# The last weight unit of a mixture-of-experts kernel: one 128-row transfer a half, or 80 rows in one and 48 in six

## The diff under test

Each half of the last unit is issued in seven transfers in place of one: rows 0 to 79 in one, and rows 80 to 127 in six of eight rows each, where the rows of one transfer lie six partitions apart (80, 86, ..., 122; then 81, 87, ..., 123; and so on). Bytes and places are the same. All seven count on the half's semaphore, and TensorE waits for 7 x 16 in place of 16.

```diff
+        SPREAD, APART = 80, 6
...
                     if (e, u) == (E - 1, UNITS - 1):
                         rows = w_down[e, BANK:2 * BANK, :].rearrange("(p c) n -> p c n", c=4)
                         for b in range(2):
-                            sp.dma_start(unit_at(start, u)[:, b * GU:(b + 1) * GU],
-                                         rows[:, 2 * b:2 * b + 2, :].rearrange("p c n -> p (c n)")
-                                         ).then_inc(last_in[b], 16)
+                            place = unit_at(start, u)[:, b * GU:(b + 1) * GU]
+                            src = rows[:, 2 * b:2 * b + 2, :].rearrange("p c n -> p (c n)")
+                            sp.dma_start(place[0:SPREAD], src[0:SPREAD]).then_inc(last_in[b], 16)
+                            for p in range(SPREAD, SPREAD + APART):
+                                sp.dma_start(place[p:P:APART], src[p:P:APART]).then_inc(last_in[b], 16)
...
                             if f % 2 == 0:
-                                pe.wait_ge(last_in[f // 2 - 2], 16)
+                                pe.wait_ge(last_in[f // 2 - 2], 16 * (1 + APART))
```

## The computation

```python
def clamped_swiglu_expert(xb, w_gu, b_gu, w_down, b_down):
    gu = xb @ w_gu + b_gu
    gate = jnp.minimum(gu[..., :D_EXPERT], SWIGLU_LIMIT)
    up = jnp.clip(gu[..., D_EXPERT:], -SWIGLU_LIMIT, SWIGLU_LIMIT)
    glu = gate * jax.nn.sigmoid(gate * SWIGLU_ALPHA)
    return ((up + 1) * glu) @ w_down + b_down
...
    x = x + g2 * rms_norm(moe(modulate(rms_norm(x, norm_g[i, 2]), sh2, sc2), *moe_w), norm_g[i, 3])
```

## Baseline

| what | value |
|---|---|
| time, median of 3 (lowest to highest) | 1193.46 us (1191.01 to 1194.05) |
| the profiled execution: time, span | 1192.71 us, 1190.2 us |
| TensorE matmuls busy | 988.3 us, 83% |
| VectorE, ScalarE busy | 275.0 us, 251.9 us |
| moved by the DMA engines | 456.68 MB, mean 384 GB/s |
| chain that ended last: DMA, TensorE, VectorE | 50%, 43%, 3% |

### Its profile

One profiled execution on the slowest core, in us unless ns is written; L12 is line 12 of the kernel. 1 busy time (PEld: TensorE's weight loads), 2 busy tenths in 40 slices (PEclk: granted clock), 3 DMA queues, 4 the chain that ended last, 5 costly groups with the idle time before them and its releaser, 6 DMA issues.

```text
span 1190.2 us, 23177 instructions
## 1 busy us (share of the span) xinstructions
PE 988.3 (83%) x9446; PEld 460.3 (39%) x9446; DVE 275.0 (23%) x703; ACT 251.9 (21%) x495; POOL 67.7 (6%) x96
## 2 busy tenths in 40 slices
PE   7999999989966799999857856777998779866666
PEld 5887754544421244444322322232443224322223
DVE  1488564251100011111100100010111011100002
ACT  2531264232211122222211211121222112211112
POOL 0122046310000000000000000000000000000000
PEclk9999999999988899999988988898999799988889
DMA  9996883899999955999999999999999999999996
GB/s 357 397 357 221 207 309 141 298 389 427 428 427 427 429 223 221 429 426 426 429 425 428 428 426 427 429 425 428 429 426 428 426 428 409 428 427 427 429 426 279
DMA packets 48059, 456.68 MB, mean 384 GB/s; under 512 B 6100, under 2 KB 8148, under 8 KB 22424
## 3 DMA queue, kind: packets, MB, share of 16 engines
q1 hardware_dynamic: 42824, 437.19, 88.7%
q0 software_dynamic: 5168, 18.48, 4.4%
HBM read 453.56 MB, written 2.10 MB: 383 GB/s over the span
## 4 chain that ended last, share of the span: by engine, by line
DMA 50%; PE 43%; DVE 3%; ACT 1%; issue 1%; SPq 1%; DVEq 0%; POOL 0%; ACTq 0%
DMA warena<-in_w_down 23%; DMA parena<-in_w_down 23%; PE psum L903 14%; PE psum L950 8%; PE psum L708 6%; DMA work<-in_w_down 2%; PE psum L594 2%; PE psum L851 2%; PE psum L837 2%; PE psum L680 1%; PE psum L725 1%; PE psum L796 1%; DMA warena<-in_w_ada_first 1%; PE psum L927 1%; PE psum L651 1%
## 5 line engine op out<-in xcount | busy, mean ns | idle before, releaser
L903 PE MATMUL psum<-warena,work 128*32 128x512 f32 x1712 | 232.9, 679 | 76.6 <-DMA warena<-in_w_gu 76.6
L903 PE MATMUL psum<-parena,work 128*32 128x512 f32 x1040 | 144.6, 685 | 48.5 <-DMA parena<-in_w_gu 48.5
L1490 DVE TENSOR_SCALAR work<-psum 128x256 f32<-128x256 f32 x47 | 20.0, 425 | 642.6 <-PE psum L903 642.6
L903 PEld LDWEIGHTS psum<-warena,work 128*32 128x32 f32 x1712 | 57.6, 115 | 231.8 <-issue 127.5
L1169 ACT ACTIVATE work<-work 128x256 f32<-128x256 f32 x47 | 19.6, 416 | 500.5 <-DVE work L1490 500.5
L950 PE MATMUL psum<-warena,work 128*32 128x256 f32 x1664 | 102.1, 382 | 17.3 <-DMA warena<-in_w_down 10.0
L903 PEld LDWEIGHTS psum<-parena,work 128*32 128x32 f32 x1040 | 34.9, 115 | 140.5 <-issue 93.0
L950 PE MATMUL psum<-parena,work 128*32 128x256 f32 x1152 | 71.7, 383 | 17.7 <-DMA parena<-in_w_down 12.3
L950 PEld LDWEIGHTS psum<-warena,work 128*32 128x32 f32 x1664 | 49.0, 109 | 55.2 <-ACT work L1171 12.5
L1169 ACT ACT_TABLE_LOAD x47 | 60.3, 1283 | 1.4 <-issue 0.5
L851 PE MATMUL psum<-work 32*128 32x256 f32 x768 | 57.1, 413 | 0.6 <-ACT work L1179 0.6
(11 more groups left out here) (222 smaller groups left out, 1069.5 us busy)
## 6 DMA issues: line engine op xcount, KB each, us to landing
warena<-in_w_gu SPq DMA_DIRECT2D x66, 2048.0 KB, 29.3
parena<-in_w_gu SPq DMA_DIRECT2D x45, 2048.0 KB, 29.3
warena<-in_w_down SPq DMA_DIRECT2D x35, 2048.0 KB, 29.1
parena<-in_w_down SPq DMA_DIRECT2D x23, 2048.0 KB, 29.3
work<-in_w_gu SPq DMA_DIRECT2D x12, 2048.0 KB, 29.4
warena<-in_w_ada_first SPq DMA_DIRECT2D x16, 512.0 KB, 14.9
warena<-in_w_qkv SPq DMA_DIRECT2D x4, 2048.0 KB, 27.3
h<-in_w_ada POOLq DMA_DIRECT2D x16, 512.0 KB, 5.1
```

The source lines that it names most:

```text
L903: mm = pe.matmul(gate_up[part_rows(q)], xgT[:, k % PC, k // PC, :], gate_and_up(unit[k // 2][:, k % 2 * GU:(k % 2 + 1) * GU], q), start=Fa ...
L1490: dve.tensor_scalar(gate_sb, psum[:, GATE_UP, 0:PW], LIMIT, None, ALU.min).then_inc(swiglu, 1)
```

## A guess before measuring

The prediction took the chain of waits to run through the DMA queue to the last unit's second half. Winning back TensorE's wait gave 1193.46 - 0.53 = 1192.9 us, range 1190.6 to 1195.2 us.

## Timing with the edit

The kernel now needs 0.72% more time.

With the change the kernel takes 1201.03 us (median of 6, 1198.96 to 1204.20); before, in the same comparison, 1192.53 us (median of 6). The ratio is 1.0072, 95% interval 1.0054 to 1.0090: the kernel became slower by 8.5 us, clear of noise.

What follows compares the result with a forecast made beforehand.

Steps and rivals of the forecast that it cites:

- The late landing gates the end, and no more than 0.53 us can be won: Last unit's second half, landing at 1178.55 us: TensorE waits 0.53 us for it, all that an earlier landing can give back.
- Half of the engines end early, and the eight-row transfers go to them: DMA queue's end, share 0.52 at 1178 us: half the engines drained, others 3.5 us behind; eight-row transfers go to the early.
- An engine moves a row of 8 KB in 0.32 us, so moving rows to the early engines relieves the late ones by 1.9 us: Last unit's halves: late engines lose 6 rows at about 0.32 us each, 1.9 us; second half lands near 1176.6 us.
- Twelve added issues, 0.33 us each or 4 us in all, hide behind the queue: DMA issue queue: twelve more issues of about 0.33 us, 4 us, hide behind 29 us of transfers already queued.
- The load of x1 moves earlier with the late engines: Load of x1, issued at 1150.65 us, landing near 1181.05 just before the final norm: lands earlier as late engines are relieved.
- The strongest way to the other side: Eight-row transfers fall on late engines: last half and x1 land 1.9 us later, about 1195.5 us; slower by over 0.3%: 0.04.

## Looking back

### Why the prediction was wrong

**The main cause.** The change lets DMA engines write rows of the last unit to SBUF partitions other than those they write in a transfer of 128 rows (below: their usual partitions), and once these rows are being moved all 16 engines move half as much. In the changed kernel the engines were busy with a share of 1.02 and moved 203 GB/s from 1178 to 1180 us; before, a share of 1.00 stood for 410 GB/s at 1175 us. A packet of 8 KB took 0.61 us in place of 0.31 (medians from 1172 to 1180 us). The second half of the last unit landed at 1188.26 us in place of 1178.55. That the place alone can do this is shown by three kernels which add the same twelve eight-row transfers to the kernel before, with the same source rows and engines, and differ only in the partitions written: with each row in its engine's usual partitions 1195.46 us (before: 1192.83), 64 partitions higher 1200.09 us (before: 1192.83), four partitions higher 1199.95 us (before: 1191.95).

Most of the loss comes with the transfer of rows 0 to 79, not with the small transfers. With rows 80 to 127 in one transfer, hence even loads and only two transfers more, the kernel took 1200.73 us. With the eight-row transfers sent to low partitions instead it took 1203.19 us (before: 1192.41), and a kernel with 128-row transfers and as many low eight-row transfers 1195.46 (before: 1192.83).

That the place is also what slows the 80-row transfer is inferred from this and not shown by itself (see what stays open).

Point by point:

- *The late landing gates the end, and no more than 0.53 us can be won.* The bound was sound and never came into play, as nothing landed earlier.
- *Half of the engines end early, and the eight-row transfers go to them.* Borne out. When twelve such transfers were added within the usual partitions, the share from 1176 to 1178 us rose from 0.51 to 0.88 at 363 GB/s, so the engines that had run dry took them. The packet records of the kernel before have 8 packets in flight at most moments from 1176 to 1178 us, so the other half was indeed empty. By the Trainium skill, "DMA: Bandwidth & Descriptors", section "Why a DMA increments its semaphore by 16 and not by 1", a transfer of eight rows runs on the lowest-numbered eight engines; the trace does not number the engines, but its shares agree.
- *An engine moves a row of 8 KB in 0.32 us, so moving rows to the early engines relieves the late ones by 1.9 us.* This is the step that failed. The 0.32 us come from transfers of 128 rows, and I carried them over to rows that go elsewhere. In the changed kernel no 8 KB row started between 1172 and 1180 us took under 0.50 us, and the median was 0.61, so the late engines had fewer rows but no less work: the unit ahead, which the change does not touch, needed 33.1 us from issue to landing in place of 29.3.
- *Twelve added issues, 0.33 us each or 4 us in all, hide behind the queue.* That they hide is borne out: seven transfers a half, each over all 128 rows, kept SyncE issuing for 24.6 us, and the kernel took 1192.56 us against 1192.83. Their size was wrong: an eight-row issue took 0.62 to 0.78 us, and x1 was issued at 1159.50 us in place of 1150.65.
- *The load of x1 moves earlier with the late engines.* It landed at 1190.80 us (1159.50 plus 31.3) in place of 1181.05, for the same reason as the last unit.
- *The strongest way to the other side was the small transfers falling on the late engines, +1.9 us.* That was not what happened, and the kernel lost 8.5 us in all. I had looked for a rival in who carries the rows, never in where they land.
- *What a wait costs beyond its length* was left out. TensorE fell idle at 1173.5 us and its granted clock went from 1.00 to 0.50; the last products took 1.98 us in place of 1.11 and the scatter 2.13 in place of 1.15, some 1.8 us in the profiled execution.

The Trainium skill, "DMA: Bandwidth & Descriptors", section "The descriptor swizzle", states that in a transfer of 128 partitions every engine writes four partitions and the four that lie 32 higher, and that these belong to one port of SBUF; and "SBUF — State Buffer", section "Door 1: The DMA port swizzle", that bandwidth depends on how many of 16 ports the partitions reach, with 196 GB/s measured for 1 MiB transfers to partitions 0 to 63. Runs here agree as far as they go: eight-row transfers at 0, 4, ..., 28 went at the full rate (408 GB/s from 1172 to 1174 us), and at 4, 8, ..., 32 they did not (336 GB/s). The runs go beyond a plain count of ports, as with the rows turned by four partitions no two engines share a port while they keep step. The Trainium skill, "DMA: Bandwidth & Descriptors", section "Back-pressure in remote DMA", says of transfers between cores that a saturated port clogs the path back to other engines. That fits the slowing of engines that wrote only to their usual partitions, but no run here looks into the path.

**What stays open.** Two readings are left: that any row away from an engine's usual partitions slows all, or that engines which fall out of step meet at one group of partitions and the rest queue up behind them. In the kernel whose added rows were written four partitions higher the rate fell only to 258 to 342 GB/s from 1172 to 1180 us, less far than with the rows 64 partitions away (201 to 285), and one in six of its 8 KB packets took at most 0.32 us, as before the change, which the second reading explains more easily. And for the 80-row transfer itself the source was not told apart: its engines also read other rows than in a 128-row transfer. Bringing the 80 rows sixteen at a time and strewing them over partitions 0 to 109 changed the time by 1 us between the medians (1199.71 against 1200.77), but this cannot tell place from source: if the 16 engines take the rows of each transfer in order, and by the map of partitions just cited, only some ten of the 80 rows reach their engine's usual partitions in either kernel (an estimate). That the place alone is enough is shown for the added rows only.

### What to carry to other kernels

In this kernel, loads into SBUF that run near the DMA limit are best left as whole transfers over all 128 partitions, and split by columns if they must be split; seven pieces of 1.1 KB a row still lost some rate (263 to 351 GB/s for 6 us), which was not felt, since half of the engines end early in the kernel before. Rows moved from one DMA engine to another are not a transfer of load: check the GB/s beside the busy share. Here a share of 1 with half the rate was the sign that engines hindered each other. And when a queue is changed at its end, look at what still stands ahead of it, since the first to pay here was a transfer that was not touched.

### What the hardware showed unexpectedly

- Rows written four partitions beside the usual ones, 0.79 MB in all, slowed the end of the queue so that the kernel took 8.0 us more than before (ratio 1.0061), against 2.6 us (ratio 1.0024) with the same rows in the usual ones.
- Twelve added transfers of 1.1 KB a row cost no time (ratio 0.9997), in spite of packets a seventh as long and a rate of 263 to 351 GB/s for 6 us: in the kernel before half of the engines stood empty from 1176 us, and here all worked (share 0.99).
- Packets of a transfer that nobody changed slowed with the rest: 16 KB took 1.12 us in place of 0.61 from 1170 to 1172 us.
- SyncE took 0.62 to 0.78 us to issue one eight-row transfer and 0.34 to 0.44 us for one of 80 rows, in the changed kernel's chain.
